# Last batch of experts of a mixture-of-experts layer: request order, early scatter, row groups and two store queues

**Profile.** One profiled execution on the slowest core, in us unless ns is written; L12 is line 12 of the kernel. 1 busy time (PEld: TensorE's weight loads), 2 busy tenths in 40 slices (PEclk: granted clock), 3 DMA queues, 4 the chain that ended last, 5 costly groups with the idle time before them and its releaser, 6 DMA issues.

```text
span 376.3 us, 6183 instructions
## 1 busy us (share of the span) xinstructions
PE 343.6 (91%) x2296; PEld 199.9 (53%) x2296; DVE 142.3 (38%) x411; ACT 109.4 (29%) x291; POOL 34.9 (9%) x79
## 2 busy tenths in 40 slices
PE   6999999999999999999999999896795797799794
PEld 5444445558974456757465465642452264263561
DVE  2000866936753255338435252241251152123113
ACT  4003446455760035042231332211311131122220
POOL 0060855303300000000000000000000000000000
PEclk9899999999999998999999999998999699789999
DMA  8999300009729939379999999999999999999913
GB/s 276 369 416 432 120 0 2 1 16 409 263 80 418 360 106 377 113 283 376 416 375 396 422 418 418 415 419 418 418 415 421 418 418 415 420 418 420 411 66 115
DMA packets 24757, 117.31 MB, mean 312 GB/s; under 512 B 5664, under 2 KB 6048, under 8 KB 16288
## 3 DMA queue, kind: packets, MB, share of 16 engines
q1 hardware_dynamic: 24736, 117.02, 77.8%
HBM read 115.97 MB, written 1.05 MB: 311 GB/s over the span
## 4 chain that ended last, share of the span: by engine, by line
PE 67%; DMA 20%; SPq 4%; ACT 2%; DVE 2%; POOL 2%; issue 2%; DVEq 0%; POOLq 0%; ACTq 0%
DMA ring<-in_w_up 18%; PE bank L939 11%; PE bank L833 7%; PE bank L702 6%; PE bank L970 5%; PE bank L893 5%; PE bank L981 5%; PE bank L949 5%; PE bank L709 4%; PE bank L778 3%; SPq L273 3%; PE bank L683 2%; PE bank L871 2%; DMA ring<-in_w_in 2%; PE bank L731 1%
## 5 line engine op out<-in xcount | busy, mean ns | idle before, releaser
L939 PE MATMUL bank<-ring,x_sb 128*32 128x512 f32 x464 | 62.7, 663 | 18.6 <-DMA ring<-in_w_up 18.6
L1330 DVE COPY zone<-bank 32x256 f32<-32x256 f32 x64 | 26.7, 417 | 79.6 <-PE bank L970 79.1
L652 ACT COPY zone<-bank 128x512 f32<-128x512 f32 x32 | 18.7, 585 | 85.9 <-PE bank L939 84.3
L949 PEld LDWEIGHTS bank<-const,zone 128*128 128x128 f32 x256 | 31.6, 191 | 14.2 <-ACT zone L652 9.8
L939 PEld LDWEIGHTS bank<-ring,x_sb 128*32 128x32 f32 x464 | 13.5, 115 | 41.7 <-DMA ring<-in_w_up 19.6
L949 PE MATMUL bank<-const,zone 128*128 128x32 f32 x256 | 33.0, 273 | 2.1 <-ACT zone L652 2.1
L970 PE MATMUL bank<-ring,zone 128*32 128x256 f32 x480 | 32.8, 391 | 1.7 <-DVE zone L1323 1.7
L643 ACT COPY zone<-bank 32x256 f32<-32x256 f32 x64 | 23.3, 364 | 32.2 <-PE bank L970 31.8
L893 PE MATMUL bank<-zone,actT 128*128 128x128 f32 x256 | 32.3, 280 | 0.0
L893 PEld LDWEIGHTS bank<-zone,actT 128*128 128x128 f32 x256 | 29.8, 192 | 2.9 <-ACT zone L652 2.1
L981 PE MATMUL bank<-zone 128*128 128x512 f32 x64 | 29.5, 604 | 0.0
(11 more groups left out here) (217 smaller groups left out, 376.5 us busy)
## 6 DMA issues: line engine op xcount, KB each, us to landing
ring<-in_w_up SPq DMA_DIRECT2D x30, 1024.0 KB, 19.8
ring<-in_w_down SPq DMA_DIRECT2D x30, 1024.0 KB, 18.3
ring<-in_w_gate SPq DMA_DIRECT2D x29, 1024.0 KB, 17.7
ring<-in_w_in SPq DMA_DIRECT2D x8, 976.0 KB, 13.6
ring<-in_w_out SPq DMA_DIRECT2D x2, 2048.0 KB, 23.1
x_sb<-in_x SPq DMA_DIRECT2D x2, 512.0 KB, 4.1
zone<-in_w_gate SPq DMA_DIRECT2D x1, 1024.0 KB, 4.9
zone<-in_w_up SPq DMA_DIRECT2D x1, 1024.0 KB, 7.1
```

What stands on the lines that cost most here:

```text
L652: act.copy(u_sb, B[5][:, :]).then_inc(s["u_ready"], 1)
L939: ins = pe_.matmul(B[5][C * j:C * j + C, :].rearrange("p (g n) -> p g n", g=2), xg[:, k, C * i:C * i + C], weights[:, k, :, :], start=(k < ...
L949: ins = pe_.matmul(B[6][:, C * c:C * c + C], u_sb[:, P * c:P * c + P], const[:, CS:CS + C], start=True, stop=True)
L1330: ins = dve.tensor_copy(y_sb[C * i:C * i + C, 256 * q:256 * q + 256], B[7][C * q:C * q + C, 0:256])
```

**Timings so far.**

| what | before |
|---|---|
| device time, median of 3 runs (lowest to highest) | 379.88 us (378.82 to 379.93) |
| span of the profiled execution | 376.3 us |
| PE busy | 343.6 us, 91% |
| DVE busy | 142.3 us, 38% |
| ACT busy | 109.4 us, 29% |
| DMA, 300 to 359 us from the span's start | about 417 GB/s |
| granted TensorE clock, 338.3 to 371.6 us | 1.00 |
| PE work of expert 28 starts | 338.08 us |
| PE work of expert 31 ends (its `down`) | 366.05 us |
| last copy of the output ends | 371.53 us |

**Task.**

```python
def one_block(args):          # rows of one expert
    toks, eid = args
    xb = h[toks]
    a = xb @ w_gate[eid]      # 1024 x 256
    u = xb @ w_up[eid]        # 1024 x 256
    return (jax.nn.silu(a) * u) @ w_down[eid]   # 256 x 1024
...
y = y.reshape(P, D) * row_w[:, None]
return jnp.zeros((T, D), h.dtype).at[row_tok].add(y)   # then added to x
```

**Patch.**

- The queue requests gate and up of expert 31 before down of expert 30, and down of expert 31 in two halves with a semaphore each.
- PE runs experts 28 and 29 as before, then scatters these two (contraction over 64 partitions, four matmuls of 512 columns). The `keep_busy` matmuls of the last batch are gone.
- Experts 30 and 31 run `up` and `fold` without a `down` between. `down_wide` puts the result in two banks by 256 columns, where each of four groups of 32 partitions has one half of the 1024 columns, each half twice: 16 matmuls of 256 columns for an expert (8 before). DVE and ACT copy one bank each (128x256). `scatter_wide` adds to the four accumulators with one matmul each of contraction 32 and 512 columns, each from partitions of its own (a row group).
- DVE prepares two further one-hot matrices (`wide_backs`) between its copy of expert 28 and its product of expert 29.
- The output is copied when both wide scatters are done, two 128x512 pieces by DVE and two by ACT, and stored from two queues.

```diff
--- before.py
+++ after.py
@@ -169,6 +169,7 @@
         qa_flat, ka_flat = qa[:, :, :].rearrange("p t n -> p (t n)"), ka[:, :, :].rearrange("p t n -> p (t n)")
         slot_row = qa_flat[:, 0:(NB + OVB) * P].rearrange("p (b n) -> p b n", n=P)
         slot_col = sb("slot_col", [P, NB + OVB])
+        wide_col = sb("wide_col", [P, 2])
...
@@ -201,6 +202,14 @@
         back2 = in_zone(2 * S).rearrange("p (a n) -> p a n", a=2)
         sil, gT = in_zone(2 * C), in_zone(2 * C).rearrange("p (j n) -> p j n", j=2)
         assert z0 <= zone.shape[1]
+
+
+        z0 = NT * D
+        y_wide = in_zone(2 * 512).rearrange("p (e n) -> p e n", e=2)
+        back_wide = in_zone(2 * S).rearrange("p (e n) -> p e n", e=2)
+        back_wide2 = in_zone(2 * S).rearrange("p (a n) -> p a n", a=2)
+        gT_wide = in_zone(2 * C).rearrange("p (j n) -> p j n", j=2)
+        assert z0 <= SLOT
...
@@ -217,7 +226,8 @@
...
+            act_sq hot_half back_half y_stored dve_step act_step pool_step
+            dn_second wide_half wide_part wide_back_ready wide_done y_out_act""".split()
...
@@ -389,7 +399,13 @@
                 for i in (0, 1):
                     reload(i, EB * b + i, EB * b + EB + i)
             for i in (2, 3):
-                reload(i, EB * (NB - 2) + i, EB * (NB - 1) + i)
+                sp.wait_ge(s["up_done"], EB * (NB - 2) + i + 1)
+                load_expert(sp, i, EB * (NB - 1) + i)
+            sp.wait_ge(s["down_done"], EB * (NB - 2) + 3)
+            load_down(sp, 2, NE - 2)
+            sp.wait_ge(s["down_done"], EB * (NB - 2) + 4)
+            for j, signal in enumerate((dn_in[3], s["dn_second"])):
+                sp.dma_start(down_w[3][:, j, :], a["w_down"][0, NE - 1, P * j:P * j + P, :]).then_inc(signal, 16)
...
@@ -405,9 +421,8 @@
                         sp.dma_start(down_w[i], a["w_down"][0].rearrange("e (j p) n -> p (e j) n", j=2)[:, bass.ds(2 * e, 2), :]).then_inc(dn_in[i], 16)
 
             for t in range(NT):
-                for hf in range(2):
-                    sp.wait_ge(s["y_out"], 2 * t + hf + 1)
-                    sp.dma_start(out[0, t * P:(t + 1) * P, 512 * hf:512 * hf + 512], staged[:, t, 512 * hf:512 * hf + 512]).then_inc(s["y_stored"], 16)
+                sp.wait_ge(s["y_out"], t + 1)
+                sp.dma_start(out[0, t * P:(t + 1) * P, 0:512], staged[:, t, 0:512]).then_inc(s["y_stored"], 16)
             sp.wait_ge(s["y_stored"], 16 * 4)
 
 
@@ -477,6 +492,8 @@
             for i in range(EB):
                 step(pool.iota(slot_col[C * i:C * i + C, 0:NB], [[EB * KEY, NB]], base=i * KEY,
                                channel_multiplier=1, allow_small_or_imprecise_dtypes=True))
+                step(pool.iota(wide_col[C * i:C * i + C, :], [[KEY, 2]], base=(NE - 2) * KEY,
+                               channel_multiplier=1, allow_small_or_imprecise_dtypes=True))
...
@@ -666,12 +683,38 @@
             batch(0, first=True)
             with act.Fori(1, NB - 1) as b:
                 batch(b)
-            batch(NB - 1, ahead=False)
+
+            def batch_last():
+
+                b = NB - 1
+                for i in range(EB):
+                    n = EB * b + i
+                    act.wait_ge(s["up_done"], n + 1)
+                    act.wait_ge(s["fold_done"], n)
+                    act.copy(u_sb, B[5][:, :]).then_inc(s["u_ready"], 1)
+                    act.wait_ge(s["fold_done"], n + 1)
+                    act.wait_ge(s["g_ready"], n)
+                    act.activation(sil, B[6][:, 0:2 * C], ACT.Silu).then_inc(s["sil_ready"], 1)
+                    if i < 2:
+                        outputs_down(b, i, False)
+                for w in range(2):
+                    act.wait_ge(s["down_done"], NE - 1 + w)
+                    act.copy(y_wide[:, w, 256:512], B[(7, 5)[w]][:, 0:256]).then_inc(s["y_act"], 1)
+
+            batch_last()
             act.wait_ge(s["nb_ready"], 1)
             n_ov = act.value_load(nb_i[0:1, 0:1], min_val=0, max_val=OVB)
             with act.If(n_ov > 0):
                 with act.Fori(0, n_ov) as v:
                     batch(v + NB, ahead=False)
+
+                act.wait_ge(s["scat_done"], 4 * n_ov + 4 * NB)
+                act.copy(st[:, 157:158], eps[:, 0:1])
+            act.wait_ge(s["wide_done"], 2)
+            for t in range(NT):
+                act.copy(staged[:, t, 512:1024], B[2 * t + 1][:, :]).then_inc(s["y_out_act"], 1)
+                act.wait_ge(s["y_out_act"], t + 1)
+                act.dma_start(out[0, t * P:(t + 1) * P, 512:1024], staged[:, t, 512:1024]).then_inc(s["y_stored"], 16)
 
 
         @block.tensor
@@ -987,12 +1030,11 @@
 
                 if not gathered:
                     pe_.wait_ge(s["hot_ready"], b + 1)
+                    pe_.wait_ge(s["y_act"], EB * b)
                     gather(0)
                     gather(1)
                 for i in range(EB):
                     n = EB * b + i
-                    if not ahead and gathered and i >= EB - 2:
-                        keep_busy(8, 4)
                     up(b, i, first, spares_used and i < 2, spares_used and i == 2)
                     if i < 2 and first:
                         key_rows(i)
@@ -1008,21 +1050,72 @@
                     if i == EB - 1 and ahead:
                         gather(1)
                     if not ahead:
-                        if gathered and i == EB - 1:
-                            keep_busy(4, 4)
                         down(b, i, first, False)
                 if ahead:
                     down(b, EB - 1, first, False)
                 else:
-                    if gathered:
-                        keep_busy(5, 4)
                     scatter(b)
+
+            def scatter_pair():
+
+                pe_.wait_ge(s["y_dve"], NE - 2)
+                pe_.wait_ge(s["y_act"], NE - 2)
+                pe_.wait_ge(s["back_ready"], NB)
+                for t in range(NT):
+                    for hf in range(2):
+                        ins = pe_.matmul(acc[t][hf][:, :], back[0:2 * C, t * P:(t + 1) * P], y_sb[0:2 * C, 512 * hf:512 * hf + 512],
+                                         start=False, stop=False, skip_group_check=True)
+                        ins.then_inc(s["scat_done"], 1)
+
+            def down_wide(w):
+
+                i, g = EB - 2 + w, (gT, gT_wide)[w]
+                pe_.wait_ge(s["g_ready"], NE - 1 + w)
+                pe_.wait_ge(dn_in[i], 16 * NB)
+                pe_.wait_ge(s["y_dve"], NE - 2 + w)
+                pe_.wait_ge(s["y_act"], NE - 2 + w)
+                for j in range(2):
+                    if w == 1 and j == 1:
+                        pe_.wait_ge(s["dn_second"], 16)
+                    for c in range(2):
+                        for q in range(4):
+                            ins = pe_.matmul(B[((4, 7), (4, 5))[w][c]][C * q:C * q + C, 0:256], g[:, j, :],
+                                             down_w[i][:, j, 512 * (q // 2) + 256 * c:512 * (q // 2) + 256 * c + 256],
+                                             start=(j == 0), stop=(j == 1), skip_group_check=True)
+                ins.then_inc(s["down_done"], 1)
+
+            def scatter_wide(w):
+
+                pe_.wait_ge(s["y_dve"], NE - 1 + w)
+                pe_.wait_ge(s["y_act"], NE - 1 + w)
+                pe_.wait_ge(s["wide_back_ready"], 1)
+                for q in range(4):
+                    t, hf = q % 2, q // 2
+                    ins = pe_.matmul(acc[t][hf][:, :], back_wide[C * q:C * q + C, w, t * P:(t + 1) * P], y_wide[C * q:C * q + C, w, :],
+                                     start=False, stop=False, skip_group_check=True)
+                ins.then_inc(s["wide_done"], 1)
+
+            def batch_last():
+
+                b = NB - 1
+                for i in range(EB):
+                    up(b, i, False, False)
+                    if i == 0:
+                        scatter(b - 1)
+                    fold(EB * b + i, False)
+                    if i < 2:
+                        down(b, i, False, False)
+                    if i == 1:
+                        scatter_pair()
+                for w in range(2):
+                    down_wide(w)
+                    scatter_wide(w)
 
             batch(0, first=True)
             batch(1, spares_used=True)
             with pe_.Fori(2, NB - 1) as b:
                 batch(b)
-            batch(NB - 1, ahead=False)
+            batch_last()
             pe_.wait_ge(s["nb_ready"], 1)
             n_ov = pe_.value_load(nb_i[0:1, 0:1], min_val=0, max_val=OVB)
             with pe_.If(n_ov > 0):
@@ -1353,10 +1446,45 @@
                 if ahead:
                     outputs_up(b, EB - 1)
 
+            def wide_backs():
+
+                for w in range(2):
+                    for m in range(2):
+                        ins = dve.tensor_scalar(back_wide2[:, m, :], key_bc[:, m, :, :].rearrange("p t n -> p (t n)"),
+                                                wide_col[:, w:w + 1], None, ALU.is_equal)
```

(41 more changed lines are left out.)

**After the run.** New time over old: 1.0142, so slower.

| what | before | after |
|---|---|---|
| device time, median of 4 runs each (lowest to highest) | 379.35 us (377.68 to 379.93) | 383.71 us (382.35 to 387.39) |
| ratio to before, 95% interval | | 1.0142 [1.0087, 1.0198] |
| span of the profiled execution | 376.3 us | 381.1 us (its own device time 382.97 us) |
| `up` of expert 28 starts, last output copy ends | 338.26, 371.53 us | 337.27, 376.84 us |
| from one to the other, called the last stretch below | 33.27 us | 39.57 us |

The kernel became slower by 1.4%. The last stretch is 6.3 us longer, the stores end 0.5 us sooner behind it, and the first part of this execution was 1.0 us shorter.

The account below looks back on a forecast made before the run. From 338 us on, the PE, ACT and DVE chain was taken to bound the last batch, not DMA. Its terms summed to 21.2 us against 20.3; with 0.5 for stores, 1.4 us more: 381.3 us, range 378.6 to 384.5.

Parts of the forecast that it names:

- the removed keep_busy matmuls: Last batch: taking out two stretches of keep_busy saves 1.98 us each, plus small remains of two more.
- a side remark: Last batch: a clock that falls without keep_busy would cost too; no time and no chance given.
- The delay by VectorE: Before the product of expert 29: DVE builds two matrices first, so this product starts 1.05 us later.
- The price of the row groups: Experts 30 and 31: a wide scatter takes about 1.1 us, estimated from `up`; 3.45 us if row groups don't overlap.
- The wide down, its copies and wide scatters: Experts 30 and 31: twice a wide `down` of 1.9 us, a copy of 0.5 us and a wide scatter.
- The output copies: End of the kernel: two rounds of output copies take 1.4 us, all behind the last scatter.
- The request order: Weight requests of the last experts: the new order gives nothing, as DMA does not bound the last batch.
- The stores: End of the kernel: stores leave in two pairs instead of one by one, an estimated 0.5 us more.

**Why the prediction was wrong.**

I forecast a small loss, 1.4 us and 381.3 us, with half of the chance on slower. The direction was right and the size was not: the loss was 4.4 us, 383.71 us against 379.35, a ratio of 1.0142 [1.0087, 1.0198]. That 383.71 us lies within the stated range of 378.6 to 384.5 us is luck, for no term of the sum stood for what made most of the loss.

**The main cause is TensorE's clock.** In the changed kernel it fell to half at about 352 us and stayed there for 10 us. This made the early scatter of experts 28 and 29 take 7.19 us instead of 3.63, and the `up` of expert 30 behind it 3.31 instead of 1.90: 5.0 us. With ten keep_busy matmuls (nothing reads their result) put into the idle time ahead of the early scatter, and all else of the change in place, the clock stayed at 1.00, the two pieces took 3.63 and 1.90 us, and the ratio to the kernel before was 1.0001 [0.9968, 1.0035].

**The step that failed** was the sum's treatment of the clock: every duration was taken from rows at full clock, and the removed keep_busy matmuls were booked as a saving of 1.98 us each. That the clock could fall without them stood in the forecast as a side remark, without a time and without a chance. It deserved a term, for the chain as forecast showed the idle time itself: 1.05 us of delay on VectorE, on top of an idle 0.57 us, and then 0.9 us for copies. The kernel before without its keep_busy matmuls in the last batch took 380.73 us, a ratio of 1.0023 [0.9983, 1.0063]; their 4 to 5 us were worth nothing clear of the noise. The clock fell there too, while TensorE waited 1.65 us for the weights of expert 30, so that most of the first 1.98 us could not have been saved in any case.

**What starts the fall and what prolongs it** are two things. The start is idle time: 0.70, 1.52 and 0.97 us idle with only 1.08 and 1.07 us of work between; with the last two filled the clock did not fall. With the 1.52 us cut to 0.57, by building VectorE's two matrices later, the clock still fell and the scatter still took 7.19 us (ratio 1.0083 [1.0039, 1.0127]). The length depended on the form of the work that follows: with the early scatter contracting over all 128 partitions instead of 64 (the other 64 hold results of experts 26 and 27), the fall came at the same place, the clock was back after 3.4 us, the scatter took 5.13 us and the next `up` 1.90, and the ratio was 1.0056 [1.0027, 1.0086]. So between these two profiles 3.5 of the 5.0 us belong to the half-filled rows under a clock that had already fallen. The rows of the kernel before held no such case: there the clock was down twice between 320 and 332 us, both times for 3 to 4 us, with full rows at work. But full rows are no surety: in the kernel before without the keep_busy matmuls of its last batch, the clock fell just ahead of the final scatter and stayed down for nearly 7 us, and this scatter over 128 partitions took 6.79 us. How much of the 10 us any other full-row work would have saved stays open.

**The delay by VectorE**, which had to build two one-hot matrices ahead of its product of expert 29, was forecast rightly. The product of 29 waited for the two matrices: 1.52 us idle ahead of the `down` of 29 instead of 0.57 is 0.95 us more, against a forecast of 1.05. In two kernels with the idle time filled and the clock at 1.00, building the matrices after the copy of 29 shortened the stretch from `up` of 28 to the last output copy from 34.72 to 33.77 us.

**The price of the row groups** was right. The forecast took 1.1 us for a wide scatter, by analogy with the four column groups of `up`. The two wide scatters took 1.14 and 1.19 us for 8 passes of 512 columns each, where 8 passes over all rows take 3.63, as in the chain of the kernel before:

```profile
339.98 3.63 PE bank L981 x8
```

The page "TensorE: Matmul & The Clock Gate" of the Trainium skill, section "Why this matters for your kernels", says that four matmuls of contraction 32 and 512 columns, each in a row group of its own, were measured at 3.07 times the rate of one after another. This trace agrees: 3.63 / 1.14 is 3.2. The same section of the Trainium skill says that a matmul over 32 partitions takes as long by itself as one over 128. No run here has such a matmul alone; with 64 partitions it is so: at full clock the early scatter took 3.63 us, as did the scatter over 128.

**The wide down, its copies and wide scatters** came to 7.15 us (368.01 to 375.16 us) for 7.0 forecast. Each wide `down`, which computes every column twice, took 1.91 us, against 1.11 us for the plain `down` of 28 and 29. The output copies behind them took 1.7 us for 1.4 forecast: ScalarE issued a store of 0.42 us between its two copies.

**The request order** was right to be counted as nothing. TensorE never waited for DMA in the last batch of the changed kernel: the weight stream ended before 359 us, and `up` of expert 31 started at 364.4 us.

**The stores** were forecast 0.5 us later, as they leave in two pairs. From the end of the last copy to the end of the span it took 4.26 us instead of 4.77, so this small term had the wrong sign. In the profiles of five variants of the changed kernel, with the same stores, it took 3.75 to 4.43 us.

**The books**, for the stretch from `up` of 28 to the last output copy, 33.27 us before: forecast +0.9, measured +6.3. Of this the clock is 5.0 us, and the other terms are 1.3. With the clock held by keep_busy matmuls it was +1.45, a little of it from these matmuls themselves, and with the matrices built later as well +0.5 us, at a ratio of 0.9985 [0.9952, 1.0017]. So even at full clock the change shows no gain clear of the noise: what it takes out (4 us of keep_busy, 3.45 us of final scatter, one hidden `down`) it puts back as early scatter, doubled `down` columns and two more rounds of copies.

**What to carry to other kernels.**

Matmuls that nothing reads are not free time to be taken out: before counting them as a saving, write down the idle times that open in their place, and price the work behind these at half clock as a case with a chance of its own. Work that fills only part of the array's rows deserves suspicion behind idle time: here a clock that had fallen stayed down all through 7.19 us of it. Filler directly ahead of it, in all of the idle time, held the clock in both kernels that had it. When passes take about twice their usual time, look at the granted clock before looking for contention, and test it with filler alone, which changes nothing else.

**What the runs showed of the hardware.**

- A fall of the clock in the middle of a chain with idle times of at most 1.52 us, none of them a DMA wait (changed kernel), and with at most 0.97 us where the matrices were built later. With the idle times of 1.52 and 0.97 us filled, the clock held.
- 8 passes of a contraction over 64 partitions and most of an `up` at half clock: 10 us down in two kernels, against 3.4 us with 128 partitions at the same place. In the kernel before without keep_busy in its last batch the clock was down for nearly 7 us around a scatter over 128 partitions, so the length differs for full rows too.
- At full clock the contraction over 64 partitions cost no more and no less than over 128: 3.63 us each.
